# A second set of raw weight slots from the mix stage on, and modulation chunks moved one product up

## The diff under test

Two things change. First, EARLY goes from 4 to 5: chunk 4 is multiplied at the end of `kv_together`, and every later chunk stands one product earlier, its transposes and sums too. The stream is ordered to match: chunks 4, 5 and 6 before v3, then a kv unit and a chunk by turns. In the same breath the past values are loaded after the first gate unit instead of after k0, and the first two bias loads move from rounds 2 and 3 to 5 and 6 on ACT.

Second, four more raw slots (`w_raw_late`, 16 KB a partition) are laid over `V`, whose last reader is `values(3)`. From unit U_LATE = U_MIX - 3 = 83 on the stream goes round ten slots: units 83 to 88 take the six old ones, 89 to 92 (mix 3 to 6) the new ones, after a wait for `valued`, 93 the slot of 83, and so on. The slot and the unit before it in that slot stand in tables.

```diff
-EARLY = 4
+EARLY = 5
...
-UNITS += chunk(EARLY) + chunk(EARLY + 1) + [KV[3]]
-for _n in range(4, 2 * PAIRS):
-    UNITS += chunk(EARLY + _n - 2) + [KV[_n]]
-UNITS += chunk(CHUNKS - 2)
+UNITS += chunk(EARLY - 1) + chunk(EARLY) + chunk(EARLY + 1)
+for _n in range(TOGETHER, 2 * PAIRS):
+    UNITS += [KV[_n]] + (chunk(EARLY + _n - 1) if EARLY + _n - 1 < CHUNKS - 1 else [])
...
-RAW, RING = 6, 4
+RAW, LATE, RING = 6, 4, 4
...
+U_LATE = U_MIX - 3
+RAW_SLOT = [u % RAW for u in range(NU)]
+for _u in range(U_LATE, NU):
+    _v = (_u - U_LATE) % (RAW + LATE)
+    RAW_SLOT[_u] = (U_LATE + _v) % RAW if _v < RAW else _v
+RAW_USE = [RAW_SLOT[:u].count(RAW_SLOT[u]) for u in range(NU)]
+RAW_BEFORE = [max((w for w in range(u) if RAW_SLOT[w] == RAW_SLOT[u]), default=None) for u in range(NU)]
...
+        late = sb("w_raw_late", [P, LATE, KD * P], F32, at)
...
-                    if u >= RAW:
-                        sp.wait_ge(*(low_at(u - RAW) if is_split(u - RAW) else done(u - RAW)))
-                    sp.dma_start(raw[:, u % RAW, :], d["weights"][u]).then_inc(raw_in[u % RAW], 16)
+                    before = RAW_BEFORE[u]
+                    if before is not None:
+                        sp.wait_ge(*(low_at(before) if is_split(before) else done(before)))
+                    if u == U_LATE + RAW:
+                        sp.wait_ge(valued, PAIRS)
+                    sp.dma_start(raw_of(u), d["weights"][u]).then_inc(raw_in[RAW_SLOT[u]], 16)
...
-                    if u == AT["k", 0, 0]:
+                    if u == U_GATE:
 
                         sp.wait_ge(xl_ready, KD)
                         sp.dma_start(V[64:P, 4, :], d["past_v"][0:64, :]).then_inc(pv_in, 16)
...
+                    for r in range(4):
+                        mod_unit(EARLY - 1, r)
...
-                    if n:
+                    if EARLY + n - 1 < CHUNKS - 1:
                         mod_turn(EARLY + n - 1)
...
+                copy_mod(EARLY - 1)
...
-                    if n in (2, 3):
-                        load_bias(n - 2)
+                    if n in (5, 6):
+                        load_bias(n - 5)
...
-                    if n:
+                    if EARLY + n - 1 < CHUNKS - 1:
                         mod_sum(EARLY + n - 1)
-                        if n == 7:
-                            norm_gain(1, SCALE2, "norm2_g", 9, range(KD))
+                    if n == 7:
+                        norm_gain(1, SCALE2, "norm2_g", 9, range(KD))
```

More of the change, by code:

```diff
@@ L257, in build @@
         sem = lambda name: ctx.enter_context(nc.semaphore(name))
-        const_in, x_in, raw_in = sem("const_in"), [sem(f"x_in{n}") for n in range(4)], [sem(f"raw_in{n}") for n in range(RAW)]
+        const_in, x_in, raw_in = sem("const_in"), [sem(f"x_in{n}") for n in range(4)], [sem(f"raw_in{n}") for n in range(RAW + LATE)]
         mix_in, past_in, pv_in, bias_in, own_in = sem("mixer_consts_in"), sem("past_k_in"), sem("past_v_in"), [sem("bias_in0"), sem("bias_in1")], sem("x_own_in")
@@ L295, in raw_at, with raw_of @@
         def raw_at(u):
-            return raw_in[u % RAW], 16 * (u // RAW + 1)
+            return raw_in[RAW_SLOT[u]], 16 * (RAW_USE[u] + 1)
+        def raw_of(u):
+            n = RAW_SLOT[u]
+            return raw[:, n, :] if n < RAW else late[:, n - RAW, :]
         def done(u):
@@ L396, in mod_unit @@
                         at = GROUP * (k % GROUPS)
-                        m = mm(ps[at:at + GROUP, bank_of("mod", q), :], stack[:, k, :], raw[:, u % RAW, 512 * x:512 * (x + 1)],
+                        m = mm(ps[at:at + GROUP, bank_of("mod", q), :], stack[:, k, :], raw_of(u)[:, 512 * x:512 * (x + 1)],
                                start=(k < GROUPS), stop=(k >= KD - GROUPS), tile_position=(0, at))
@@ L577, in mix_unit @@
                             pe.wait_ge(yc_ready, 1)
-                        m = mm(ps[:, bank + b, 0:NO], raw[:, u % RAW, tile(k)], rows[:, i, :], start=(i == 0), stop=(i == n - 1))
+                        m = mm(ps[:, bank + b, 0:NO], raw_of(u)[:, tile(k)], rows[:, i, :], start=(i == 0), stop=(i == n - 1))
                     m.then_inc(unit_done, 1)
@@ L710, in upper @@
                         act.wait_ge(*done(SPLIT[SPLIT.index(u) - RING]))
-                    nc.scalar.activation(hi[:, slot(u), :], raw[:, u % RAW, :], ACT.Copy).then_inc(hi_ready, 1)
+                    nc.scalar.activation(hi[:, slot(u), :], raw_of(u), ACT.Copy).then_inc(hi_ready, 1)
                 def load_table(n, func):
@@ L941, in lower @@
                     dve.wait_ge(hi_ready, SPLIT.index(u) + 1)
-                    nc.vector.tensor_tensor(lo[:, slot(u), :], raw[:, u % RAW, :], hi[:, slot(u), :].bitcast(F32), ALU.subtract).then_inc(lo_ready, 1)
+                    nc.vector.tensor_tensor(lo[:, slot(u), :], raw_of(u), hi[:, slot(u), :].bitcast(F32), ALU.subtract).then_inc(lo_ready, 1)
                 def rest(out, rows, high):
```

## The program it belongs to

```python
mod = silu(cond) @ w_mod + b_mod             # 1024 x 6144: shift1, scale1, gate1, shift2, scale2, gate2
h = rmsnorm(x, norm1_g) * (1 + scale1) + shift1
q, k, v, p_in, c_in, g_in = split(h @ w_in)
y_a = attention(q, k, v, past_k, past_v, rpb) @ w_oa       # windowed, plus all context keys
y_b = pool_mixer(p_in, w_pool, pool_scale) @ w_ob
y_c = conv_mixer(c_in, w_dw, ...) @ w_oc
g = sigmoid(g_in + b_gate)                                 # three gates a channel
x = x + gate1 * ((g0 * y_a + g1 * y_b + g2 * y_c) @ w_out)
h2 = rmsnorm(x, norm2_g) * (1 + scale2) + shift2
a, b = split(h2 @ w_gu)
x = x + gate2 * ((silu(a) * b) @ w_down)
y = rmsnorm(x, final_g)                                    # new k and v of the context go out too
```

## Where the time went without the edit

| what | value |
|---|---|
| median of 3 runs | 459.14 us (457.55 to 462.56) |
| the profiled execution, its own time | 463.03 us |
| its span, first to last instruction, slowest core (core 2) | 460.9 us |
| spans of the eight cores | 451.4 to 460.9 us |
| PE busy on core 2 | 408.9 us (89%) |
| DVE, ACT, POOL busy | 315.6, 223.2, 128.5 us |

### Profiler output for the unedited kernel

The page is one execution under the profiler, slowest core; times in us unless marked ns, Lnnn a source line. Parts: engine busy times, 40 slices in busy tenths (PEclk is TensorE's granted clock), DMA queues, the critical chain, the costliest instruction groups (busy, mean ns, idle before and its releaser), DMA issues.

```text
span 460.9 us, 7461 instructions; the slowest of 8 cores (451.4 to 460.9 us)
## 1 busy us (share of the span) xinstructions
PE 408.9 (89%) x2852; PEld 369.6 (80%) x2852; DVE 315.6 (68%) x575; ACT 223.2 (48%) x394; POOL 128.5 (28%) x164
## 2 busy tenths in 40 slices
PE   0576999999997998699789998878999999999993
PEld 0215787788887998688789997848999999999993
DVE  0497452222217999999998578667899888868753
ACT  4416142122243673654467726338576666666530
POOL 0000040000001039999600000531635554422310
PEclk9988999999998999989999999978999999999998
DMA  7999839996863859534435178807787888859701
GB/s 180 323 273 304 272 136 287 306 306 237 255 244 113 261 165 310 170 122 164 137 118 183 47 233 243 298 7 293 270 262 269 264 260 253 255 202 308 242 0 58
DMA packets 32131, 99.46 MB, mean 216 GB/s; under 512 B 4576, under 2 KB 7776, under 8 KB 32096
## 3 DMA queue, kind: packets, MB, share of 16 engines
q1 hardware_dynamic: 30944, 96.62, 65.0%
q10 hardware_dynamic: 1152, 2.36, 1.8%
HBM read 98.18 MB, written 0.79 MB: 215 GB/s over the span
## 4 chain that ended last, share of the span: by engine, by line
PE 69%; DVE 16%; DMA 9%; ACT 3%; issue 2%; SPq 0%; DVEq 0%; ACTq 0%
PE ps L379 22%; PE ps L428 15%; PE ps L380 9%; DMA w_raw<-weights_dram 7%; PE ps L397 5%; PE ps L489 5%; DVE w_lo L942 4%; PE ps L578 3%; DMA x<-xT_dram 2%; PE ps L503 2%; PE ps L490 2%; PE ps L414 1%; DVE conv_tap L1081 1%; DVE conv L1081 1%; DVE gates L997 1%
## 5 line engine op out<-in xcount | busy, mean ns | idle before, releaser
L942 DVE TENSOR_TENSOR w_lo<-w_raw,w_hi 128x1024 fp32r<-128x1024 f32 x116 | 145.6, 1260 | 29.7 <-ACT w_hi L711 29.0
L711 ACT ACTIVATE w_hi<-w_raw 128x1024 fp32r<-128x1024 f32 x116 | 120.9, 1055 | 64.7 <-PE ps L380 35.0
L379 PE MATMUL ps<-h_hi_lo,w_hi 128*128 128x320 f32 x352 | 92.6, 350 | 2.8 <-DVE h_hi_lo L1263 2.7
L380 PE MATMUL ps<-h_hi_lo,w_lo 128*128 128x160 f32 x352 | 83.6, 238 | 0.0
L379 PEld LDWEIGHTS ps<-h_hi_lo,w_hi 128*128 128x128 f32 x352 | 67.0, 190 | 4.2 <-issue 3.5
L380 PEld LDWEIGHTS ps<-h_hi_lo,w_lo 128*128 128x128 f32 x352 | 68.1, 194 | 0.0
L489 PE MATMUL ps<-x_mixers_hi_lo,w_hi 128*128 128x320 f32 x224 | 61.3, 355 | 2.9 <-DVE w_lo L942 2.8
L428 PE MATMUL ps<-x_hi_lo,w_hi 128*128 128x416 f32 x256 | 60.8, 360 | 3.0 <-DVE x_hi_lo L969 3.0
L428 PEld LDWEIGHTS ps<-x_hi_lo,w_hi 128*128 128x128 f32 x256 | 47.9, 192 | 6.9 <-issue 5.8
L490 PE MATMUL ps<-x_mixers_hi_lo,w_lo 128*128 128x160 f32 x224 | 53.3, 238 | 0.0
L379 PE MATMUL ps<-hidden_hi_lo,w_hi 128*128 128x320 f32 x176 | 46.2, 348 | 0.0
(11 more groups left out here) (171 smaller groups left out, 681.2 us busy)
## 6 DMA issues: line engine op xcount, KB each, us to landing
w_raw<-weights_dram SPq DMA_DIRECT2D x172, 512.0 KB, 5.0
x<-xT_dram SPq DMA_DIRECT2D x4, 832.0 KB, 11.4
bias<-rpb_dram ACTq DMA_DIRECT2D x8, 288.0 KB, 3.8
x_own<-xT_dram SPq DMA_DIRECT2D x1, 640.0 KB, 5.4
yT_dram<-x_normed SPq DMA_DIRECT2D x4, 160.0 KB, 2.1
past_k<-past_kT_dram SPq DMA_DIRECT2D x1, 512.0 KB, 12.3
v<-past_v_dram SPq DMA_DIRECT2D x2, 128.0 KB, 10.2
v<-past_v_dram SPq DMA_DIRECT2D x1, 256.0 KB, 9.4
```

The lines of the kernel that those rows point to most:

```text
L379: mm(out[:, 0:2 * NO], wh, rows[:, 0:2 * NO], start=first, stop=False)
L380: return mm(out[:, 0:NO], wl, rows[:, 0:NO], start=False, stop=last)
L711: nc.scalar.activation(hi[:, slot(u), :], raw[:, u % RAW, :], ACT.Copy).then_inc(hi_ready, 1)
L942: nc.vector.tensor_tensor(lo[:, slot(u), :], raw[:, u % RAW, :], hi[:, slot(u), :].bitcast(F32), ALU.subtract).then_inc(lo_ready, 1)
```

## Expected

PE's work was taken as the floor, with only its waits and slow clock winnable. Core 5's terms, 0.95 + 4.44 + 1.3 = 6.7 us, off the 459.14 median gave 452.4, range 446.5 to 457.5.

## Timing with the edit

Run time went down by 1.4%.

The changed kernel took 452.53 us (median of 4 runs, 452.05 to 453.47), the kernel before 458.55 us on the same chip (457.55 to 462.56): a ratio of 0.9855, 95% interval 0.9823 to 0.9887, or 6.0 us less. The profiled execution took 452.37 us with a span of 450.3 us on its slowest core, now core 3.

What follows compares the result with a forecast made beforehand.

Steps and rivals of the forecast that it cites:

- Seam, 4.44: From keys to queries: PE's 2.84 us wait goes, and with it 1.6 us of slow clock in the four queries.
- the upper bound: At the change from keys to queries, 4.44 us won was taken; the lower bound was 2.84 alone.
- the 1.6: Four queries took 9.87 us against 8.28 at full clock; the excess was laid to PE's slow clock after the gap.
- Chunks earlier, 0.95 won: Key-value stage: chunk waits for weight loads fall from 2.95 us to 2.0, so 0.95 us won.
- the 2.0 forecast: Key-value stage: chunks 5 and 7 together still wait 2.0 us for their late loads, each L - 5.5.
- L: Time from issue to landing of the first load of a burst in the key-value stage, taken as 6.5 us.
- Out stage, 1.3: Out products: `up_a` 0 loads earlier, so the last product needn't wait; 1.3 us won on core 5, 6.25 on core 2.
- The rival in which the slots do nothing: Out stage stays as it is because something else holds `up_a` 0's low part: 453.7 us, chance 0.13.
- Past values and bias: Loads moved to behind the first gate unit and three rounds later on ACT's queue: worth nothing.
- the cover: Gate loads queue behind the moved past values on SP without making ACT wait; if that failed, 1.3 us lost.
- The wait for `valued`: SP waits at mix 3 for the last `values`, 13 us before PE gets there: costs nothing.
- Up and down units: PE is busy throughout 127.75 us at clock 1.00; nothing to win, the slots only make loads come earlier.

Runs made afterwards that it cites:

- the slots alone: Kernel before with only the ten raw slots added, on the old order of chunks, past values, bias and sums: ratio 0.9935, 3.0 us less.
- Early slots: Changed kernel with four more raw slots for chunks 4 to 7, laid over the squares of x: ratio 0.9797, and 0.9800 when run again.
- past values back: Changed kernel with past values loaded behind k0's load and the first two bias loads in rounds 2 and 3 again: ratio 0.9852.
- the old order with early slots: Kernel before with chunk 10's sum behind the first three low parts, ten slots for chunks 4 to 6 and from the mix stage: ratio 0.9823.
- the sum behind: Kernel before with one DVE edit, chunk 10's sum moved behind the first three low parts of the query units: ratio 0.9875, 5.8 us less.

## Review

### Why the prediction was right, and where it failed

The time came out as forecast (452.5 for 452.4), but that it came so close is luck: two of the three terms were wrong, in opposite directions.

*Seam, 4.44: right.* The sum alone, moved, gave 5.8 (4.2 to 7.4); the gap and the queries together fell by 2.84 + 1.36 = 4.20 on the mean core. The choice of the upper bound held: with the gap the queries took 9.1 to 11.3 us, without it 8.3 to 8.4 on every core in the profile after and on the first two of the other chips. On the last two chips some cores took 8.5 to 9.5 without any gap. That all of the 1.6 was the slow clock is not so. On cores 1 and 4 the clock stayed up behind the gap and the queries still took 9.12: about 0.8 of it is the clock (9.9 where it fell, less 9.12) and 0.8 is DVE, which was still behind at the later queries. Both went with the gap.

*Chunks earlier, 0.95 won: not borne out.* On the chip of the first comparison the mean core lost 1.51 at the chunks before and 1.08 after, but the slowest core 2.94 before and 3.30 after. On the two chips that ran both orders, the old order cost the mean core 0.83 to 0.88, the new one with six slots there 1.44 to 1.70. The four profiles of each order in the table have means of 1.02 and 1.45: rather a loss of some 0.4 us than a gain of 0.95, though not all were taken on one chip.

The step that failed is the price of a last unit that comes late. The prediction has it due 1.4 us after the chunk's start, as if the four units ran one after the other, each in a quarter of 1.86. The kernel puts each unit into two of four groups of 32 rows (`mod_unit`, the tile position), and in the trace the matmuls of two units start within 0.02 us of each other; a unit that comes late and runs by itself takes 0.98 us. So the transposes start 1.03 us after the last load has landed: 67.5 to 68.54 in chunk 5, 84.9 to 85.93 in chunk 7, and so, in the profiles of all runs, at every chunk at full clock whose last load came late. To cost nothing that load must be there 1.86 - 1.03 = 0.83 us after the chunk's start, 0.57 sooner than reckoned.

The landing itself was forecast well on core 3. Chunk 5's last load was to land 1.25 + 6.5 = 7.75 us after the first of its burst was issued, and landed after 7.6; chunk 7's was to take 2.5 + 6.5 = 9.0 and took 9.4. The chunks started 5.5 and 6.6 us after that first issue, for 5.3 and 6.6 forecast. So 7.64 - 5.47 - 0.83 = 1.34 and 9.41 - 6.62 - 0.83 = 1.96: of the 1.30 by which core 3 lost more than the 2.0 forecast, the late units' price is 2 x 0.57 = 1.14. That the landings came out is luck in part, since both terms were off. The first landing came early, 5.5 and 5.1 us after issue and not the 6.5 taken for L, and the next load 2.1 and 3.0 us behind it and not 1.25; of the four steps after that three were 1.24 to 1.30, one 2.25. The stretches 65:71 and 80:86 above moved 280 and 324 GB/s, not the 418 of a single microsecond.

The Trainium skill ("HBM Reference", Specifications (TRN2)) gives a core whose pair streams too a share of about 358 GB/s, an estimate of 1.46 us a load. The six steps of these two bursts lie on both sides of it, 1.24 to 1.30 and 2.10 to 3.01 us.

The places were right on core 3 (chunks 5 and 7, each by its last loads), but that chunk 6 waits nowhere fell: on core 6 it lost 1.22, and core 2 lost nothing at any chunk.

*Out stage, 1.3: too small.* The mean core gained 2.98 and the slots alone 3.0 (1.8 to 4.3). The mechanism was as told: `up_a` 0 was issued at 278.9, 3.3 after the first out product at 275.6, landed 7.2 later, and from the last out product at 293.25 to `rstd` at 297.61 it took 4.36 (4.44 was worked out). What failed is the reading that core 2's slow out stage was an extra of one execution, so that core 5's row has the price. Core 5 is one of the four cores whose clock stayed up; on the other four the clock fell behind the waits of this stage, which then took up to 28.49 us, and with six slots and the new order, on another chip, three cores again had an out stage of over 26.6. The rival in which the slots do nothing is excluded by their own experiment.

*What was costed at nothing.* Past values and bias: no worth shown, but 1.3 us, the price named for the case that the cover goes, lies within the interval. The wait for `valued`: right; the five loads from 250.7 on landed at most 9.5 us after issue, by 262.8, and PE reached mix 3 at 263.63 without idling. Up and down units: right, 93.30 and 93.33 on the mean core.

Early slots turn the term that failed into a gain: their ratio was 0.9797 and 0.9800, that of the changed kernel 0.9855 and 0.9874 and of its near twin (past values back) 0.9852. The kernel with early slots beats the kernel before beyond doubt, and the changed one by some 0.5%, with intervals that still touch (0.9828 and 0.9823).

Open stays what lowered the clock of the old order with early slots, and whether that alone kept it from gaining.

### What to carry to other kernels

Look first for who stands behind a wait in an engine's queue: one sum moved behind three instructions gave as much as moving seven chunks. Where units run side by side, price a late one by what it takes alone (0.98 us here), not by its share of the whole (0.46). Read the waits, and the granted clock behind each, on every core, since the slowest decides and another core may be the slowest next time. Memory that is dead for a while can serve as slots where loads come in bursts; in the late stages two more did as well as four.

### What the runs showed of the hardware

The chips took 458.6 to 469.3 us for the same kernel. A part of it has a place: where the two kernels were first compared the mix stage ran at clock 1.00 (262:274 above). On the other chips it ran at 0.81, with six slots (the sum behind, core 5) and with ten (early slots, core 0):

```profile
262.00:274.00 12.00, 12.00 (x76) 12.00 (x75) 8.58 (x15) 3.29 (x7) 0.00 (x0) 0.81 0.65 205
```
```profile
262.00:274.00 12.00, 12.00 (x75) 12.00 (x74) 8.71 (x15) 3.24 (x6) 0.00 (x0) 0.81 0.92 313
```

The stage took 20 to 22 us there in place of 18.5, and the same matmul forms, four in a row, 0.83 us in place of 0.71. PE was busy throughout and before, so this is neither of the two levels behind a gap.
